# Gate transfers on another queue, weight rounding on another engine, and a new place for pieces of VectorE work in the first stage

### Which function is being tuned?

```python
h = rmsnorm(x, p['norm_mix'])
z = h @ p['w_in']
(d_q, d_k, d_v, d_beta, d_alpha, d_gate,
 l_q, l_k, l_v, l_i, l_f, l_o, s_u) = jnp.split(z, _split_points(), axis=-1)
...
beta = jax.nn.sigmoid(d_beta.astype(f32))
g = -jnp.exp(p['dn_a_log']) * jax.nn.softplus(d_alpha + p['dn_dt_bias'])
...
b = jnp.cumsum(jax.nn.log_sigmoid(_to_blocks(f_pre, c)), axis=-1)
...
_, _, hr, hi = lax.associative_scan(combine, (ar, ai, xr, xi), axis=1)   # S5
```

### What does the change do?

- The gate transfers leave SyncE's queue and go, in the same order and with the same waits, to GpSimd's queue, ahead of the transfers of `Toep`.
- `win_hi` of tiles 16 to 26 is computed by ScalarE in a piece `WH` at block 0 of the tile before; GpSimd keeps the subtraction that gives `win_lo`.
- In the plan, `LO 0` and `LO 1` go from behind tiles 8 and 9 to behind tile 4; `T 1` from tile 5 to tile 7, block 0; `R 1` from 7 to 8; `R 2` from (10, 0) to (11, 0); `R 3` from (12, 2) to (13, 0); the `S` rounds, `Y`, `y1` and `yo` one tile later.
- The table `decay` is no longer built for all 8 groups in `T 2` but for the groups of a round in each `S` piece, and it and the four buffers `rq` lie in another place.

```diff
@@ new_stage @@
-            left = [s for n, s in sems.items() if n not in carried + ("h0_in", "bc_in", "toep_in", "pad_in")]
+            left = [s for n, s in sems.items() if n not in carried + ("h0_in", "bc_in", "toep_in", "pad_in", "gate_out", "cell_in")]
@@ build @@
-        BL_flat = KQ(2 * ST * 128)
-        BL = BL_flat.rearrange("p (m n) -> p m n", m=2 * ST)
-        decay = KQ(ST * CC5).rearrange("p (s c) -> p s c", s=ST)
+        BL = KQ(2 * ST * 128).rearrange("p (m n) -> p m n", m=2 * ST)
+        rq_flat = dk.rearrange("p n t -> p (n t)")[:, TA:TA + 4 * 3 * CC5]
+        decay = dk.rearrange("p n t -> p (n t)")[:, TA + 4 * 3 * CC5:TA + 5 * 3 * CC5].rearrange("p (s c) -> p s c", s=3)
@@ the plan @@
-                 (3, 2): [("u1s", 1), ("u2", 0), ("u2", 1)], (4, 2): [("u2", 2), ("u2", 3)], (5, 2): [("u2s", 0), ("T", 1)],
-                 (6, 2): [("bt", k) for k in range(4)] + [("R", 0)], (7, 2): [("R", 1)], (8, 2): [("LO", 0)], (9, 2): [("LO", 1)],
-                 (10, 0): [("R", 2)], (14, 0): [("W0",)], (14, 2): [("kf", 0), ("kf", 1), ("LO", 2)], (15, 0): [("T", 2), ("XI",)],
-                 (16, 0): [("S", 0, 0), ("S", 0, 1)], (16, 2): [("S", 1, 0), ("S", 1, 1)], (17, 0): [("S", 2, 0), ("S", 2, 1)],
-                 (17, 2): [("Y", 0), ("Y", 1)] + [("y1", k) for k in range(4)], (18, 0): [("yo", 0)], (22, 0): [("GE", 0)],
+                 (3, 2): [("u1s", 1), ("u2", 0), ("u2", 1)], (4, 2): [("u2", 2), ("u2", 3), ("LO", 0), ("LO", 1)], (5, 2): [("u2s", 0)],
+                 (6, 2): [("bt", k) for k in range(4)] + [("R", 0)], (7, 0): [("T", 1)], (8, 2): [("R", 1)],
+                 (11, 0): [("R", 2)], (14, 0): [("W0",)], (14, 2): [("kf", 0), ("kf", 1), ("LO", 2)], (15, 0): [("T", 2), ("XI",)],
+                 (17, 0): [("S", 0, 0), ("S", 0, 1)], (17, 2): [("S", 1, 0), ("S", 1, 1)], (18, 0): [("S", 2, 0), ("S", 2, 1)],
+                 (18, 2): [("Y", 0), ("Y", 1)] + [("y1", k) for k in range(4)], (19, 0): [("yo", 0)], (22, 0): [("GE", 0)],
...
-        then(12, 2, "R", 3)
+        then(13, 0, "R", 3)
+        for n in range(FIRST_SPLIT + 1, NT_IN):
+            then(n - 1, 0, "WH", n)
@@ SyncE @@
-                    if n == 5:
-                        sp_.wait_ge(*evacuated(turn(2, NB - 1)))
...
-                    if n == 6:
-                        sp_.wait_ge(sem("ext_ready"), 1)
...
-                    if n == 10:
-                        sp_.wait_ge(sem("r_dve"), 1)
...
-                    if n == 12:
-                        sp_.wait_ge(sem("r_dve"), 2)
...
@@ GpSimd @@
+                pool.wait_ge(*evacuated(turn(2, NB - 1)))
+                for k in range(4):
+                    pool.dma_start(scr_g[k].rearrange("c g t -> g c t"), rows[32 * k:32 * k + H, 1, 0:SEQ].rearrange("g (c t) -> g c t", c=NC)).then_inc(sem("gate_out"), 16)
+                    pool.dma_start(scr_gs[k], rows[32 * k:32 * k + H, 1, SEQ:T]).then_inc(sem("gate_out"), 16)
+                pool.wait_ge(sem("ext_ready"), 1)
+                pool.wait_ge(sem("gate_out"), 128)
+                for k in range(4):
+                    pool.dma_start(cell_raw[k][0:H * NC, :], scr_g[k].rearrange("c g t -> (c g) t")).then_inc(sem("cell_in"), 16)
+                    pool.dma_start(cell_raw[k][64:NCELL, 0:DS], scr_gs[k]).then_inc(sem("cell_in"), 16)
+                pool.wait_ge(sem("r_dve"), 1)
+                pool.dma_start(scr_c[0].rearrange("c g k -> (c g) k"), cell_end[0:H * NC, :]).then_inc(sem("gate_out"), 16)
+                pool.wait_ge(sem("gate_out"), 144)
+                pool.dma_start(per_chunk[:, 0, :].rearrange("g (c k) -> g c k", c=NC), scr_c[0].rearrange("c g k -> g c k")).then_inc(sem("cell_in"), 16)
+                pool.wait_ge(sem("r_dve"), 2)
+                pool.dma_start(scr_c[1].rearrange("c g k -> g c k"), per_chunk[:, 1, :].rearrange("g (c k) -> g c k", c=NC)).then_inc(sem("gate_out"), 16)
+                pool.wait_ge(sem("gate_out"), 160)
+                pool.dma_start(carry[0:H * NC, :], scr_c[1].rearrange("c g k -> (c g) k")).then_inc(sem("cell_in"), 16)
...
-                for n in range(FIRST_SPLIT, NT_IN):
-                    i = n - FIRST_SPLIT
-                    pool.wait_ge(sem(f"w{n % 3}"), 16 * (n // 3 + 1))
-                    if i >= 2:
-                        pool.wait_ge(sem("gemm"), turn(n - 2, 2) + 1)
-                    if i == 0:
-                        continue
-                    pool.tensor_tensor(win_hi[i % 2], ring[n % 3], ones[:, 0:1].to_broadcast([P, KT * P]), ALU.mult).then_inc(sem("win_hi"), 1)
-                    pool.wait_ge(sem("win_hi"), i)
-                    pool.tensor_tensor(win_lo[n % 3], ring[n % 3], win_hi[i % 2], ALU.subtract).then_inc(sem("win_lo"), 1)
+                for n in range(FIRST_SPLIT + 1, NT_IN):
+                    pool.wait_ge(sem("win_hi"), n - FIRST_SPLIT)
+                    pool.tensor_tensor(win_lo[n % 3], ring[n % 3], win_hi[(n - FIRST_SPLIT) % 2], ALU.subtract).then_inc(sem("win_lo"), 1)
@@ ScalarE @@
+                def WH_(n):
+                    i = n - FIRST_SPLIT
+                    act.wait_ge(sem(f"w{n % 3}"), 16 * (n // 3 + 1))
+                    if i >= 2:
+                        act.wait_ge(sem("gemm"), turn(n - 2, 2) + 1)
+                    act.activation(win_hi[i % 2], ring[n % 3], ACT.Copy).then_inc(sem("win_hi"), 1)
@@ VectorE, T 2 and S @@
-                    step(dve.tensor_copy(decay, S(MAG8).unsqueeze(2).to_broadcast([P, ST, CC5])))
-                    step(dve.memset(decay[:, :, 0:1], 0.0))
...
-                rq = [BL_flat[:, 512 * k:512 * (k + 1)] for k in range(4)]
+                rq = [rq_flat[:, 3 * CC5 * k:3 * CC5 * (k + 1)] for k in range(4)]
...
+                    step(dve.tensor_copy(decay[:, 0:n], sp[:, MAG8, s0:s1].unsqueeze(2).to_broadcast([P, n, CC5])))
+                    step(dve.memset(decay[:, 0:n, 0:1], 0.0))
...
-                    d = decay[:, s0:s1, :].rearrange("p s n -> p (s n)")
+                    d = decay[:, 0:n, :].rearrange("p s n -> p (s n)")
```

More of the change, by code:

```diff
@@ L503, in _ @@
                     sp_.dma_start(ring[n % 3], t["w_in"][n]).then_inc(sem(f"w{n % 3}"), 16)
-                    if n == 5:
-                        sp_.wait_ge(*evacuated(turn(2, NB - 1)))
-                        for k in range(4):
-                            sp_.dma_start(scr_g[k].rearrange("c g t -> g c t"), rows[32 * k:32 * k + H, 1, 0:SEQ].rearrange("g (c t) -> g c t", c=NC)).then_inc(sem("gate_out"), 16)
-                            sp_.dma_start(scr_gs[k], rows[32 * k:32 * k + H, 1, SEQ:T]).then_inc(sem("gate_out"), 16)
-                    if n == 6:
-                        sp_.wait_ge(sem("ext_ready"), 1)
[L512 to L515, removed]
-                    if n == 10:
-                        sp_.wait_ge(sem("r_dve"), 1)
-                        sp_.dma_start(scr_c[0].rearrange("c g k -> (c g) k"), cell_end[0:H * NC, :]).then_inc(sem("gate_out"), 16)
-                        sp_.wait_ge(sem("gate_out"), 144)
-                        sp_.dma_start(per_chunk[:, 0, :].rearrange("g (c k) -> g c k", c=NC), scr_c[0].rearrange("c g k -> g c k")).then_inc(sem("cell_in"), 16)
-                    if n == 12:
-                        sp_.wait_ge(sem("r_dve"), 2)
-                        sp_.dma_start(scr_c[1].rearrange("c g k -> g c k"), per_chunk[:, 1, :].rearrange("g (c k) -> g c k", c=NC)).then_inc(sem("gate_out"), 16)
-                        sp_.wait_ge(sem("gate_out"), 160)
-                        sp_.dma_start(carry[0:H * NC, :], scr_c[1].rearrange("c g k -> (c g) k")).then_inc(sem("cell_in"), 16)
                     if n == FIRST_SPLIT + 4:
@@ L967, in R_ @@
                         act.activation(c_em, c_m, ACT.Exp, scale=-1.0).then_inc(sem("r_act"), 1)
-                follow({"B": B_, "SI": SI_, "HI": HI_, "W0": W0_, "LS": LS_, "bt": bt, "u1": u1, "u1s": u1s, "u2": u2, "u2s": u2s, "kf": kf, "Y": Y_,
+                follow({"B": B_, "SI": SI_, "HI": HI_, "W0": W0_, "WH": WH_, "LS": LS_, "bt": bt, "u1": u1, "u1s": u1s, "u2": u2, "u2s": u2s, "kf": kf, "Y": Y_,
                         "y1": y1, "R": R_, "GE": GE_, "gl": gl, "XT": XT_})
```

### What does the profiler show before the change?

One profiled execution on the slowest core, in us unless ns is written; L12 is line 12 of the kernel. 1 busy time (PEld: TensorE's weight loads), 2 busy tenths in 40 slices (PEclk: granted clock), 3 DMA queues, 4 the chain that ended last, 5 costly groups with the idle time before them and its releaser, 6 DMA issues.

```text
span 667.3 us, 15129 instructions; the slowest of 8 cores (657.1 to 667.3 us)
## 1 busy us (share of the span) xinstructions
PE 605.3 (91%) x6425; PEld 552.2 (83%) x6425; DVE 337.0 (51%) x727; ACT 207.3 (31%) x510; POOL 106.2 (16%) x113
## 2 busy tenths in 40 slices
PE   7899835987999999996989887899999999999996
PEld 5566835977989999996989787779984899999996
DVE  6787572799705675746867676644402211110001
ACT  4407742530042434235344532323211521110100
POOL 5720000542203423405113100000000000000000
PEclk9999987987789999996999898997888988889999
DMA  8611523411101421113110034008954497777820
GB/s 204 181 63 38 133 80 111 95 38 40 49 1 38 106 90 52 32 24 98 37 43 18 9 108 150 2 26 275 343 185 139 128 298 242 247 237 262 294 99 32
DMA packets 31281, 77.50 MB, mean 116 GB/s; under 512 B 6070, under 2 KB 14976, under 8 KB 31088
## 3 DMA queue, kind: packets, MB, share of 16 engines
q1 hardware_dynamic: 30416, 75.60, 36.7%
q0 software_dynamic: 800, 0.95, 0.8%
HBM read 73.68 MB, written 2.26 MB: 114 GB/s over the span
## 4 chain that ended last, share of the span: by engine, by line
PE 45%; DVE 4%; DMA 2%; ACT 2%; issue 1%; POOL 1%; DVEq 0%; SPq 0%; POOLq 0%
PE ps L2247 22%; PE ps L1619 8%; PE ps L2282 3%; PE ps L2310 2%; PE ps L1672 2%; DMA s_mem<-memT_in 1%; PE ps L2274 1%; DVE regA L1966 1%; PE ps L1721 1%; PE ps L1708 1%; PE ps L1666 1%; PE ps L1600 1%; PE ps L1695 1%; DVE regA L2005 1%; ACT regA L1855 0%
## 5 line engine op out<-in xcount | busy, mean ns | idle before, releaser
L643 PE MATMUL ps<-regA_ra,more_ra 128*128 128x344 f32 (+1 forms) x288 | 95.0, 330 | 2.9 <-POOL regW_ra L606 2.9
L644 PE MATMUL ps<-regH_ra,more_ra 128*128 128x344 f32 (+1 forms) x288 | 93.6, 325 | 0.0
L645 PE MATMUL ps<-regA_ra,regW_ra 128*128 128x344 f32 (+1 forms) x288 | 93.4, 324 | 0.0
L643 PEld LDWEIGHTS ps<-regA_ra,more_ra 128*128 128x128 f32 x288 | 55.6, 193 | 4.1 <-issue 3.7
L644 PEld LDWEIGHTS ps<-regH_ra,more_ra 128*128 128x128 f32 x288 | 55.4, 192 | 0.3
L645 PEld LDWEIGHTS ps<-regA_ra,regW_ra 128*128 128x128 f32 x288 | 55.4, 193 | 0.0
L2459 DVE TENSOR_TENSOR s_mem<-ps,s_mem 128x132 f32<-128x132 f32 x24 | 7.1, 295 | 80.2 <-PE ps L2247 76.1
L650 PE MATMUL ps<-regH,regW 128*128 128x135 f32 x192 | 29.6, 322 | 19.4 <-DMA regW<-w_in_in 19.4
L650 PEld LDWEIGHTS ps<-regH,regW 128*128 128x128 f32 x192 | 28.5, 231 | 20.1 <-DMA regW<-w_in_in 20.1
L1619 PE MATMUL ps<-regH,regA 64*64 64x64 f32 x960 | 33.6, 223 | 7.9 <-ACT regH L1884 4.8
L1619 PEld LDWEIGHTS ps<-regH,regA 64*64 64x64 f32 x960 | 31.1, 139 | 9.0 <-ACT regH L1884 5.1
(11 more groups left out here) (481 smaller groups left out, 1152.7 us busy)
## 6 DMA issues: line engine op xcount, KB each, us to landing
regA<-wst_in SPq DMA_DIRECT2D x40, 512.0 KB, 4.9
regH<-wst_in SPq DMA_DIRECT2D x40, 512.0 KB, 4.8
regW<-w_in_in SPq DMA_DIRECT2D x27, 512.0 KB, 4.3
feat<-wst_in SPq DMA_DIRECT2D x8, 384.0 KB, 6.3
s_mem<-scr SPq DMA_DIRECT2D x20, 96.0 KB, 3.4
s_mem<-scr_h SPq DMA_DIRECT2D x17, 96.0 KB, 3.0
regA<-xT_in SPq DMA_DIRECT2D x2, 688.0 KB, 10.2
regA<-xT_in SPq DMA_DIRECT2D x1, 1376.0 KB, 17.5
```

Of the source, the lines that this page charges most:

```text
L643: pe.matmul(bank[:, 0:bw(b)], hi, in_hi[:, k, blk(b)], start=(k == 0), stop=False)
L644: pe.matmul(bank[:, 0:bw(b)], hi, in_lo[:, k, blk(b)], start=False, stop=False)
L645: ins = pe.matmul(bank[:, 0:bw(b)], lo, in_hi[:, k, blk(b)], start=False, stop=(k == KT - 1))
```

### What were the times without the change?

| | before |
|---|---|
| time, median of 3 runs | 666.6 us (664.14 to 699.82) |
| profiled execution's own time | 669.05 us |
| its span, slowest core (cores 657.1 to 667.3) | 667.3 us |
| TensorE busy | 605.3 us, 91% |
| VectorE busy | 337.0 us, 51% |
| ScalarE busy | 207.3 us, 31% |
| GpSimd busy | 106.2 us, 16% |
| TensorE busy, 72 to 85 us | 10.98 of 13.00 us |
| TensorE busy, 85 to 100 us | 4.62 of 15.00 us |
| TensorE busy, 100 to 115 us | 7.84 of 15.00 us |
| TensorE busy, 130 to 145 us | 12.11 of 15.00 us |
| TensorE busy, 145 to 160 us | 11.45 of 15.00 us |

### What was expected?

TensorE was taken to set the first stage's pace but starve for weights, with VectorE's gate chain binding next. Gains of 7.2 + 2.9 + 3.6 = 13.7 us, less about 2.7, gave 11 us: 655.5 us, range 648 to 664.

### What happened to the run time?

The kernel now needs 0.8% more time.

The changed kernel takes 669.29 us (median of 20 runs, 665.49 to 701.68) against 664.63 us for the kernel before (20 runs, 657.39 to 699.82). The ratio of the undisturbed executions is 1.008, with a 95% interval of 1.0053 to 1.0106: about 5 us slower, where 11 us faster was forecast. Ratios here leave out executions in which a die ran at a lower clock, while medians and highest times include them; in the last pair of runs every one of the changed kernel's had cores at a lower clock, so its ratio of 1.038 (1.0286 to 1.0474) settles nothing and its trace is read on its cores 0 and 1 alone.

What follows compares the result with a forecast made beforehand.

Steps and rivals of the forecast that it cites:

- which wait goes, and what binds next: First stage, own tiles: weight waits of 11.42 and 6.00 us leave the queue; VectorE's gate chain then sets tile 15.
- the term of the two trips: First stage, R 1 to R 3: two DRAM trips stay at 22.7 us, so tile 15 starts 7.2 us sooner.
- 2.7 us in all for slower trips and clock: Taken off the summed gain: about 2.7 us for slower trips on GpSimd's queue and a lower granted TensorE clock.
- The slower way that I named: First stage: four transfers take 4 us more each on GpSimd's queue, R 3 starts 16 us later, kernel near 673 us.
- tile 16: First stage, ahead of tile 16: TensorE's 2.89 us wait goes because GpSimd no longer makes the high parts.
- the S rounds: First stage, S rounds one tile later: TensorE's 3.6 us wait there for VectorE goes.

Runs made afterwards that it cites:

- the last pair of runs: The kernel before and the changed kernel, both unedited, run again on one chip: medians 671.01 and 676.49 us, ratio 1.038.
- the variants: The changed kernel with one edit each: R 3 behind the split 0.9901, S and Y earlier 1.0049, trips on ScalarE's queue 1.0048, gates back on SyncE's 1.0100.

### Why was the prediction wrong?

The forecast was 655.5 us, a gain of 11 us; the change costs 0.8%, some 5 us.

**The main cause.** The transfers of the gates moved to GpSimd's queue, and the weight loads of the own tiles run freely: these tiles end 9.6 us sooner (mean core, 107.4 instead of 117.0 us). All of it is lost at once, because the next piece, the split of tile 15's weights, stands on VectorE behind R 3 (a piece of the gate arithmetic), and R 3 waits for two trips through DRAM. With R 3 put behind the split, one line, the changed kernel took 0.9901 (0.9878 to 0.9925) of the kernel before instead of 1.008 (1.0053 to 1.0106), the first block of tile 15 was done 13.5 us sooner and the stage ended 11.0 us sooner; 1.7 to 2.5 us of these two may be the session's. The gap between the two ratios, 1.8% or some 12 us, is the size of the whole forecast. The step of the prediction that failed is the 22.7 us that it kept for these trips: they grew to 29.3 us.

**Right: which wait goes, and what binds next.** That the queue's waits cost TensorE its weights, and that not these but VectorE's gate chain would then set the start of tile 15, held. TensorE was to idle some 10 us ahead of tile 15; it idled 8.6 us on the mean core. R 1 was to end near 90.9 us because T 1 now stands behind the first convolution; it ended at 89.2 us on the mean core.

**Wrong, the term of the two trips.** From the end of R 1 to R 3 I kept the 22.7 us of the kernel before, and allowed 2.7 us in all for slower trips and clock. On core 7 of the changed kernel it took 29.3 us; on the mean core the two trips grew from 18.8 to 26.5 us. So tile 15 started not 7.2 us but 0.7 us sooner on the mean core. Its first block was even done 1.5 us later: behind the 8.6 us of idle time it ran at a granted clock of 0.61 instead of 1.00 and took 6.3 us instead of 4.0. Within one session the trips took 24.6 to 24.8 us on GpSimd's queue, 23.0 us with the four small transfers on ScalarE's queue, and 17.3 us with all gate transfers back on SyncE's: of some 7.4 us between the extremes only 1.6 to 1.8 belong to GpSimd's queue. The rest comes, as far as the rows show, from weight loads that now run beside the small transfers: during the first transfer the core's DMA engines were busy 3% of the time on SyncE's queue and 81% on GpSimd's, and it took 3.8 and 5.5 us. No run took the loads away alone, so that part is argued. The prediction treated the trips' length as a property of the transfers. The Trainium skill, "DMA: Bandwidth & Descriptors", Specifications, gives about 1 us to the first byte on GpSimd's path and 0.6 us on the hardware path; four transfers would by that estimate differ by 1.6 us, and the 1.6 to 1.8 us measured between GpSimd's and ScalarE's queue agree.

The slower way that I named, 4 us more for each of four transfers on GpSimd's queue, had the right step at about half the size, 7.7 us more for the four, and blamed the queue for what is mostly not the queue's.

**Right, tile 16, with a price left out.** The 2.89 us wait for GpSimd's low part ahead of tile 16 is gone on all eight cores. But the high parts now stand in ScalarE's order, and ahead of tile 25 TensorE waits 1.04 or 1.05 us for a low part that GpSimd computes behind them, on every core of every kernel with this rounding and on none of the kernel before.

**Wrong, the S rounds.** The 3.6 us between the rounds went, as forecast. But one tile later, round 2 stands behind the 5 us convolution of tile 17 on VectorE. I looked at where the rounds wait and not at what waits for them: TensorE stood idle for 5.5 us ahead of Y (the S5 output), 2 us of it because an operation of VectorE beside one of GpSimd took 2.15 instead of 0.18 us, and Y then ran 2.6 us longer, at a granted clock of 0.50 instead of 0.63. Together that is 8.1 us. Against it stand the 3.6 us and the 6.8 us at 0.50 that followed them in the kernel before, so that from tile 16 to tile 19 the changed kernel takes 66.0 us instead of 64.0: a loss of 2.0 us where 3.6 us of gain were forecast. With the rounds and Y put back one tile, the wait ahead of Y was 2.5 us, and the kernel took 1.0049 (1.0032 to 1.0065) of the kernel before, some 2 us less than the changed one; the intervals overlap. Of the clock, the Trainium skill, "TensorE: Matmul & The Clock Gate", What's actually happening, says that it has two levels and is at the lower one behind idle time; the stretch at 0.50 directly behind 5.4 us without a matmul agrees.

**What stays open.** In the first pair of traces, of the kernel before and the changed one, the stage adds up on the mean core: 1.5 us lost up to the first block of tile 15, 3.7 us gained up to that of tile 16, 2.0 us lost from there to tile 19 and 0.7 us behind it, so it ends 0.4 us later. The span is 2.1 us longer, less than half of the measured 5 us. In a second pair, read on two cores, the span is 4.4 us longer: 2.0 us in the stage, 1.8 in the hand-over to the second stage, 0.5 in the second stage. About 0.7 us of the hand-over goes with the transfers' queue: with all gate transfers back on SyncE's it was 8.4 us as before, against 8.7 to 9.6 us in all the others. Yet that kernel is no faster than the kernel before (1.0100, 1.0043 to 1.0156), so the move of the transfers is not the reason for the remainder. The second stage took 119.9 us on the mean core before and 122.5 us after in the first pair, but in the variants it took 119.3 to 121.3 us, and single cores differ by more, so what the change does to it is not shown. ScalarE's rounding was not undone alone: the 1.0 us ahead of tile 25 is its cost in the stage as far as TensorE's waits show it.

### What carries over to other kernels?

When a blocked queue is freed, look at what the next engine does in order, and move whatever waits for a slow round trip from in front of the critical piece to behind it: one line was worth 1.8% here, while the changed kernel with and without the moved queue took 1.008 and 1.0100 of the kernel before. Take the measured latency of a small transfer as holding for the traffic beside it; these rows fit a latency that grows when the change starts more traffic there. When a piece is moved to a later slot, check the consumer too, and count the clock as well as the wait: behind 8.6 us of idle time the next block took 6.3 us instead of 4.0.

### What did the runs show of the hardware?

- A round trip of 48 times 8 bytes through DRAM, two transfers, took 8.0 to 10.4 us on the mean core on SyncE's queue, with loads held back behind it, and 10.9 to 14.6 us on GpSimd's queue beside them. Issuing it cost GpSimd 0.54 to 0.62 us for each transfer.
- On a hardware queue one such transfer of 384 bytes still took 8.8 us from issue to landing while 512 KB weight loads were in flight.
- VectorE's operations at times take ten times as long while GpSimd computes. Timeline of the changed kernel, core 7; the first row is an operation of the same size just before:

```profile
131.94 0.19 DVE L1015 TENSOR_TENSOR s_mem<-feat 128x32 f32<-128x32 f32 x1
132.16 2.37 DVE L1016 TENSOR_TENSOR feat<-s_mem 128x32 f32<-128x32 f32 x1
```

```profile
132.08 2.40 POOL L596 TENSOR_TENSOR regW_ra<-regW,more_ra 128x1024 fp32r<-128x1024 f32 x1 [9.54 <-ACT more_ra L830]
```

In the kernel before, with twice as many such operations on GpSimd, VectorE was busy for 337.0 us, in the changed one for 323.6 us; the change also altered VectorE's own work, so not all of this is shown to come from GpSimd. One such operation lay on the path to Y: an operation of 128x34 that took 2.15 us, where its neighbours take 0.18, from 177.18 us, beside a 2.71 us operation of GpSimd from 176.56. In the kernel with S and Y one tile earlier no GpSimd work ran there, and it took 0.20 us.

- Behind 8.9 us without a matmul TensorE's granted clock was 0.55 over the first block of tile 15 (changed kernel, core 7), and the block took 6.8 us; without the idle time it was 1.00 and 4.0 us.
